# Second block: the main products of the recurrence's gates in three passes from high and low parts; the short convolution's first tap on ScalarE, channel sums shared with GpSimd

## The diff under test

1. The main products of the gates take three `fp32r` passes in place of one float32 product. The corners stay as they were. For this ScalarE copies the eight gate tables (`split_gate`, 128 by 384 each) and the four groups of v (128 by 768 each) into high parts, and GpSimd subtracts them for the low parts (`rest_gate`). These stand between the halves, by the tables `GATE_HI_AFTER` and `GATE_REST_AFTER`.
2. The short convolution's first tap and its copied first column move from VectorE to ScalarE (`short_first`).
3. Of the three `rest_half` that VectorE did beside the recurrence (16, 17, 18), two go to GpSimd.
4. The sum over the eight channel chunks, one reduction on VectorE, becomes four additions, two of them on GpSimd (`CHANNEL_SUMS`).
5. Two copies into X move from after halves 3 and 4 to after halves 0 and 1.

```diff
-REST_LRU, REST_SCAN = (16, 17, 18), (23, 24, 25, 26)
+SHORT_TAPS, SHORT_ADDS = (1, 2, 3, 0), 3
+SHORT_FIRST = {4: (0,), 5: (1,), 6: (2, 3), 7: (4, 5)}
+REST_LRU, REST_SCAN = (18,), (23, 24, 25, 26)
+GATE_UNITS = tuple((gate, g) for g in range(RG) for gate in "ax")
+GATE_HI = GATE_UNITS[:5] + (("v", 0), ("v", 1)) + GATE_UNITS[5:6] + (("v", 2), ("v", 3)) + GATE_UNITS[6:]
+GATE_REST = GATE_UNITS[:6] + (("v", 0), ("v", 1)) + GATE_UNITS[6:] + (("v", 2), ("v", 3))
+GATE_HI_AFTER = {2: GATE_HI[0:1], 3: GATE_HI[1:2], 4: GATE_HI[2:3], 5: GATE_HI[3:4], 6: GATE_HI[4:5], 7: GATE_HI[5:8], 8: GATE_HI[8:11], 9: GATE_HI[11:]}
+GATE_REST_AFTER = {6: GATE_REST[0:1], 7: GATE_REST[1:2], 8: GATE_REST[2:3], 9: GATE_REST[3:4], 10: GATE_REST[4:5], 11: GATE_REST[5:]}
+CHANNEL_SUMS = (16, 21)
...
 GpSimd
+            def rest_gate(gate, g):
+                raw, hi, rest = gate_views(gate, g)
+                pool.wait_ge(operand_hi_ready, GATE_HI.index((gate, g)) + 1)
+                nc.gpsimd.tensor_tensor(rest, raw, hi.bitcast(F32), ALU.subtract).then_inc(pads_rests_ready, 1)
...
+                if n == CHANNEL_SUMS[0]:
+                    pool.wait_ge(lru_ps, RG)
+                    for i in range(2):
+                        pool.wait_ge(tap_step[i], TAPS_A * 2)
+                    link(nc.gpsimd.tensor_tensor(two_sums, CU[:, 0:2, :], CU[:, 2:4, :], ALU.add))
                 if n == REST_LRU[0]:
                     pool.wait_ge(lru_square, RG)
...
+                if n == CHANNEL_SUMS[1]:
+                    for i in range(2):
+                        pool.wait_ge(tap_step[i], TAPS_A * 3)
+                    nc.gpsimd.tensor_tensor(two_sums, two_sums, CU[:, 4:6, :], ALU.add).then_inc(sum_ready, 1)
...
+                for gate, g in GATE_REST_AFTER.get(n, ()):
+                    rest_gate(gate, g)
...
 ScalarE
+            def short_first(pair):
+                act.wait_ge(z_bank_free, Z_BANKS + 2 * (IN2_ORDER.index(C_XB // 2 + pair) + 1))
+                if pair >= 2:
+                    for i in range(2):
+                        act.wait_ge(short_step[i], SHORT_ADDS * (pair - 1))
+                acc = PS[:, B_SHORT + pair % 2, :].rearrange("p (c t) -> p c t", c=2)
+                nc.scalar.activation(acc[:, :, 0:1], VEC[...].unsqueeze(2), ACT.Copy).then_inc(short_first_ps, 1)
+                for i in range(2):
...
+                    nc.scalar.activation(acc[:, i, 1:T], Z[:, Z_XB + n, 0:T - 1], ACT.Identity, scale=CBW[:, tap:tap + 1],
+                                         bias=VEC[:, V_CBB + n:V_CBB + n + 1]).then_inc(short_first_ps, 1)
+
+            def split_gate(gate, g):
...
+                raw, hi, _ = gate_views(gate, g)
+                nc.scalar.activation(hi, raw, ACT.Copy).then_inc(operand_hi_ready, 1)
...
                 take_z(n)
-                if n in (3, 4):
-                    tt = n - 3
+                if n in (0, 1):
+                    tt = n
...
+                for pair in SHORT_FIRST.get(n, ()):
+                    short_first(pair)
                 if n == ACT_H:
                     split_h()
                 if n + HI < IN2_HALVES:
                     split_half(n + HI)
+                for gate, g in GATE_HI_AFTER.get(n, ()):
+                    split_gate(gate, g)
...
 VectorE, short_conv
-                link(nc.vector.tensor_copy(acc[:, :, 0:1], VEC[...].unsqueeze(2)))
-                for step, k in enumerate((1, 2, 3, 0)):
+                for step, k in enumerate(SHORT_TAPS[1:]):
...
-                        if step == 0:
-                            ins = nc.vector.tensor_scalar(acc[:, i, 1:T], Z[:, Z_XB + n, 0:T - 1], ..., ALU.mult, ALU.add)
...
 VectorE, beside the recurrence
-            rest_half(REST_LRU[0])
...
-                if g < 2:
-                    rest_half(REST_LRU[1 + g])
+                if g == 0:
+                    rest_half(REST_LRU[0])
...
-            nc.vector.tensor_reduce(Z[:, Z_GA, :], CU.rearrange("p k t -> p t k"), AX_X, ALU.add).then_inc(sum_ready, 1)
+            dve.wait_ge(sum_ready, 2)
+            link(nc.vector.tensor_tensor(two_sums, two_sums, CU[:, 6:8, :], ALU.add))
+            nc.vector.tensor_tensor(two_sums[:, 0, :], two_sums[:, 0, :], two_sums[:, 1, :], ALU.add).then_inc(sum_ready, 1)
...
 TensorE, the gates
-            pe.wait_ge(bd_loaded, 16 * N_BD)
-            pe.wait_ge(v2_ready, 1)
...
+                pe.wait_ge(pads_rests_ready, 2 + 1 + max(GATE_REST.index((gate, g)) for gate in "axv"))
+                _, v_high, v_low = gate_views("v", g)
...
                         for o in outs:
-                            nc.tensor.matmul(gate_place(g, q + o), bd[:, o, 32 * o:32 * o + P], VB[:, 3 * g + o, :], start=True,
-                                             stop=False, skip_group_check=True)
+                            three_passes(gate_place(g, q + o), [(high[:, o, :], low[:, o, :], v_high[:, o, :], v_low[:, o, :])], True, False)
```

More of the change, by code:

```diff
@@ L127, in build @@
         tri_neg = masks[:, 0, :]
+        masks_at = nc.sbuf_base - 4 * 6 * P
         neg_ones = masks[:, 1, :]
@@ L147, in build @@
         g_first = sb("g_first", [P, D])
+        g_first_at = nc.sbuf_base - 4 * D
         g_last = sb("g_last", [P, D])
@@ L211, in build @@
         BDA_most, BDA_last = gate_table(ga_place[:, 0:BD // RG * 3], 3), gate_table(gb_place[:, BD:BD + BD // RG], 1)
+        two_sums = Z[:, Z_GA:Z_GA + 2, :]
         inv_ln = masks[:, 0:2, :].rearrange("p a b -> p (a b)")
@@ L248, in build, with gate_views @@
         h_hi, h_rest = parts("h_hi", at_chunk(Z_XB), RC, T), parts("h_rest", at_rb, RC, T)
+        unit, step = BD // RG, 192 + 32
+        rest_at = {(gate, g): at_chunk(Z_GB) + 4 * BD if (gate, g) == ("a", RG - 1) else at_chunk({"a": Z_GA, "x": Z_GB}[gate]) + 4 * unit * g
+                   for gate, g in GATE_UNITS}
+        hi_at = {("a", 0): masks_at, ("a", 1): g_first_at, ("a", 2): at_chunk(Z_SB), ("a", 3): at_chunk(Z_SB + 3)}
+        hi_at.update({("x", g): at_chunk(Z_SA) + 4 * 3 * P * g for g in range(RG)})
+        gate_hi = {(gate, g): parts(f"gate_{gate}_hi{g}", hi_at[gate, g], 3, P) for gate, g in GATE_UNITS}
+        gate_rest = {(gate, g): parts(f"gate_{gate}_rest{g}", rest_at[gate, g], 3, step) for gate, g in GATE_UNITS}
+        v_hi, v_rest = parts("v_hi", at_ab, RC, T), parts("v_rest", at_rb, RC, T)
+        def gate_views(gate, g):
+            if gate == "v":
+                rows_ = slice(3 * g, 3 * g + 3)
+                return VB[:, rows_, :], v_hi[:, rows_, :], v_rest[:, rows_, :]
+            at = (rest_at[gate, g] - mem_at) // 4
+            raw = mem[:, at:at + 3 * step].rearrange("p (o n) -> p o n", n=step)
+            return raw[:, :, 0:P], gate_hi[gate, g][:, :, :], gate_rest[gate, g][:, :, 0:P]
         a_hi, a_rest = parts("a_hi", at_chunk(Z_GA), KC, T), parts("a_rest", at_cu, KC, T)
@@ L293, in build @@
         late_hi_ready, late_rest_dve = sem("late_hi_ready"), sem("late_rest_dve")
-        out_hi_ready, out_rest_ready, h_rest_ready = sem("out_hi_ready"), sem("out_rest_ready"), sem("h_rest_ready")
+        operand_hi_ready, out_rest_ready, h_rest_ready = sem("operand_hi_ready"), sem("out_rest_ready"), sem("h_rest_ready")
         in1_hi_ready, in1_rest_ready = sem("in1_hi_ready"), sem("in1_rest_ready")
@@ L299, in build @@
         f_squared, f_hi_ready = sem("f_squared"), sem("f_hi_ready")
-        pads_ready = sem("pads_ready")
+        pads_rests_ready = sem("pads_rests_ready")
         consts = sem("consts")
@@ L335, in build @@
         z_ps, z_bank_free = sem("z_ps"), sem("z_bank_free")
-        sum_ready, v2_ready = sem("sum_ready"), sem("v2_ready")
+        sum_ready, short_first_ps = sem("sum_ready"), sem("short_first_ps")
         lru_ps, lru_gates, lru_input, lru_exp = sem("lru_ps"), sem("lru_gates"), sem("lru_input"), sem("lru_exp")
@@ L620, in _ @@
                 load_z(n)
-            sp.wait_ge(pads_ready, 1)
+            sp.wait_ge(pads_rests_ready, 1)
             for bd, w, g0, g1 in ((BDX, A["w_rg_x_2"], 0, RG), (BDA_most, A["w_rg_a_2"], 0, 3), (BDA_last, A["w_rg_a_2"], 3, RG)):
@@ L707, in _ @@
             link(nc.gpsimd.memset(ga_place, 0.0))
-            nc.gpsimd.memset(gb_place, 0.0).then_inc(pads_ready, 1)
+            nc.gpsimd.memset(gb_place, 0.0).then_inc(pads_rests_ready, 1)
             pool.wait_ge(z_hi_ready, 1)
@@ L714, in _ @@
             ins.then_inc(z_rest_ready, 1)
-            nc.gpsimd.memset(UP[:, :, 0:PAD], 0.0).then_inc(pads_ready, 1)
+            nc.gpsimd.memset(UP[:, :, 0:PAD], 0.0).then_inc(pads_rests_ready, 1)
+            def rest_gate(gate, g):
+                raw, hi, rest = gate_views(gate, g)
+                pool.wait_ge(operand_hi_ready, GATE_HI.index((gate, g)) + 1)
+                nc.gpsimd.tensor_tensor(rest, raw, hi.bitcast(F32), ALU.subtract).then_inc(pads_rests_ready, 1)
             pool.wait_ge(z_rest_ready, 2)
             for n in range(2, IN2_HALVES):
+                if n == CHANNEL_SUMS[0]:
```

(62 more changed lines are left out.)

## The computation

```python
z = jnp.einsum("bsd,de->bse", h, w_in[l]) + b_in[l]
va, ga, xb, gb, sa, sb = jnp.split(z, cuts, axis=-1)      # 1024, 1024, 1536, 1536, 1024, 1024 channels

u = va * jax.nn.sigmoid(ga)
u = causal_depthwise_conv(u, conv_a_w[l], conv_a_b[l])    # 31 taps
u = jax.nn.silu(layer_norm(u, ln_g[l], ln_b[l]))          # mean and variance over the channels
y_a = jnp.einsum("bsc,cd->bsd", u, w_a_out[l])

v = causal_depthwise_conv(xb, conv_b_w[l], conv_b_b[l])   # 4 taps
# rg_lru: r and i = sigmoid of block-diagonal products of v, 16 heads of 96 channels
r = jax.nn.sigmoid(block_diag_linear(v, w_a, b_a))
i = jax.nn.sigmoid(block_diag_linear(v, w_x, b_x))
log_a = -LRU_C * r * jax.nn.softplus(-lam)
a = jnp.exp(log_a)
bterm = jnp.sqrt(-jnp.expm1(2.0 * log_a)) * i * v
# h[t] = a[t] * h[t-1] + bterm[t], then h * gelu(gb) goes through w_b_out
```

## The kernel as it stood

| what | value |
|---|---|
| time, median of 3 runs | 1045.32 us (1043.55 to 1048.36) |
| profiled execution, own time | 1046.53 us |
| profiled execution, span | 1044.8 us |
| TensorE matmul busy | 874.3 us (84%) |
| VectorE busy | 522.1 us (50%) |
| ScalarE busy | 350.3 us (34%) |
| GpSimd busy | 123.6 us (12%) |
| chain of waits, by engine | PE 51%, DMA 31%, DVE 13%, ACT 2% |

### Profiler output for the unedited kernel

The page is one execution under the profiler, slowest core; times in us unless marked ns, Lnnn a source line. Parts: engine busy times, 40 slices in busy tenths (PEclk is TensorE's granted clock), DMA queues, the critical chain, the costliest instruction groups (busy, mean ns, idle before and its releaser), DMA issues.

```text
span 1044.8 us, 18000 instructions
## 1 busy us (share of the span) xinstructions
PE 874.3 (84%) x7847; PEld 708.3 (68%) x7847; DVE 522.1 (50%) x842; ACT 350.3 (34%) x471; POOL 123.6 (12%) x63
## 2 busy tenths in 40 slices
PE   8999988774647646485748999999999999999997
PEld 8998855442424223242424799599999999989985
DVE  4567553230211203130212699999997766544542
ACT  5755111000100000000102654577657455523521
POOL 1052000000000000000010688406010000000000
PEclk9999899986877878786879999999999999999999
DMA  9827979999999999999999555145487644465421
GB/s 340 265 86 317 400 306 427 427 428 425 427 428 428 430 427 428 430 428 428 430 428 390 162 176 194 48 162 161 161 256 247 215 167 164 162 206 197 162 80 41
DMA packets 86624, 299.99 MB, mean 287 GB/s; under 512 B 12265, under 2 KB 50597, under 8 KB 74149
## 3 DMA queue, kind: packets, MB, share of 16 engines
q1 hardware_dynamic: 86421, 299.13, 73.1%
q10 hardware_dynamic: 144, 0.00, 0.0%
HBM read 298.07 MB, written 1.05 MB: 286 GB/s over the span
## 4 chain that ended last, share of the span: by engine, by line
PE 51%; DMA 31%; DVE 13%; issue 2%; ACT 2%; SPq 1%; DVEq 0%; ACTq 0%
DMA mem<-in_w_up 26%; PE PS L1922 12%; PE PS L1923 11%; PE PS L1924 11%; PE PS L2149 8%; DVE PS L1675 7%; PE PS L2162 3%; DMA mem<-in_w_down 2%; DMA mem<-in_w 2%; DVE ring_rest L1650 2%; DMA mem<-in_w_in 1%; PE PS L2133 1%; ACT mlp_hi L1110 1%; PE PS L1896 1%; DVE mem L1738 1%
## 5 line engine op out<-in xcount | busy, mean ns | idle before, releaser
L2149 PE MATMUL PS<-mem 128*32 128x256 f32 x2048 | 157.3, 475 | 139.1 <-DMA mem<-in_w_up 139.1
L2149 PEld LDWEIGHTS PS<-mem 128*32 128x32 f32 x2048 | 84.4, 136 | 213.5 <-issue 145.7
L1924 PE MATMUL PS<-HT_hi,ring_rest 128*128 128x256 f32 x752 | 212.6, 283 | 0.0
L1450 DVE TENSOR_TENSOR mem<-mem,PS 128x128 f32<-128x128 f32 x32 | 12.2, 381 | 265.0 <-ACT mem L888 265.0
L1924 PEld LDWEIGHTS PS<-HT_hi,ring_rest 128*128 128x128 f32 x752 | 143.8, 191 | 0.0
L1922 PE MATMUL PS<-HT_hi,z_hi 128*128 128x256 f32 x432 | 122.6, 284 | 0.2
L1923 PE MATMUL PS<-HT_rest,z_hi 128*128 128x256 f32 x432 | 122.2, 283 | 0.0
L888 ACT ACTIVATE mem<-PS 128x128 f32<-128x128 f32 x32 | 8.9, 279 | 276.1 <-PE PS L2149 276.1
L1813 DVE TENSOR_TENSOR ring_rest<-mem,mlp_hi 128x4096 fp32r<-128x4096 f32 x16 | 70.8, 4424 | 57.0 <-ACT mlp_hi L1110 56.7
L704 POOL TENSOR_TENSOR ring_rest<-mem,z_hi 128x2048 fp32r<-128x2048 f32 x19 | 87.6, 4625 | 88.1 <-DVE mem L1725 46.7
L1675 DVE SCALAR_TENSOR_TENSOR PS<-mem,CAW,PS 128x256 f32<-128x256 f32 x232 | 91.3, 480 | 0.0
(11 more groups left out here) (352 smaller groups left out, 1770.1 us busy)
## 6 DMA issues: line engine op xcount, KB each, us to landing
mem<-in_w_gate SPq DMA_DIRECT2D x32, 2048.0 KB, 16.7
mem<-in_w_up SPq DMA_DIRECT2D x32, 2048.0 KB, 21.0
mem<-in_w_down SPq DMA_DIRECT2D x31, 2048.0 KB, 12.7
mem<-in_w SPq DMA_DIRECT2D x16, 2048.0 KB, 8.4
mem<-in_w_in SPq DMA_DIRECT2D x30, 1024.0 KB, 5.3
mem<-in_w_in SPq DMA_DIRECT2D x4, 2048.0 KB, 19.0
mem<-in_w_b_out SPq DMA_DIRECT2D x4, 1536.0 KB, 8.7
mem<-in_w_out SPq DMA_DIRECT2D x4, 1024.0 KB, 12.0
```

The costliest lines, as they stand in the source:

```text
L1924: ins = nc.tensor.matmul(dst, s_rest, m_hi, start=False, stop=stop and n == len(terms) - 1, skip_group_check=True)
L2149: ins = nc.tensor.matmul(PS[SLOTS * j:SLOTS * (j + 1), bank, 0:2 * F_STRIP].rearrange("p (w n) -> p w n", w=2), xg[:, k, :], w[:, :, k, F_ ...
```

## Forecast, written ahead of the run

The prediction took TensorE and VectorE as tied up to the output projections. A projection ending some 2.5 us earlier and most of a 1.29 us wait removed made 4 us together, forecasting 1041.2 us, range 1038.3 to 1045.0 us.

## Timing with the edit

About level: a run takes 0.25% less time than it did.

| what | before | after |
|---|---|---|
| time, median of 18 runs each | 1045.28 us (1043.55 to 1048.36) | 1042.48 us (1040.93 to 1046.13) |
| ratio, with its 95% interval | | 0.9975 (0.9966 to 0.9984) |
| profiled execution: own time, span | 1046.53, 1044.8 us | 1042.26, 1040.2 us |
| TensorE, VectorE busy | 874.3, 522.1 us | 873.6, 510.2 us |
| ScalarE, GpSimd busy | 350.3, 123.6 us | 362.6, 150.2 us |

A forecast was written before the change was run, and what follows sets the result against it.

The forecast's parts named there:

- TensorE and VectorE are tied at the end of the projection: Before the output projections: TensorE runs almost without a gap, VectorE's work ends last, and TensorE waits 1.29 us for it.
- TensorE's gain from the gates: Gate products on TensorE: three-pass main products, 8.6 us against 13.5 us, estimated to gain 3.5 to 4.5 us with remaining type changes.
- The 4 us: Total gain up to the output projections: projection ending some 2.5 us earlier, plus most of the 1.29 us wait removed.
- moving the short convolution's first taps off VectorE becomes waiting: Before the second long convolution: about 6 us of taps go, but VectorE waits for ScalarE's take of half 9.
- ScalarE's copies push the second long convolution by 2 us: Two parts of v and a gate table, about 2 us, precede ScalarE's take of half 9 and push it later.
- VectorE reaches the end of the recurrence's squares 2.5 us earlier: VectorE's recurrence: two low parts of 2.28 us leave, 4.5 us, less the 2 us push, gives 2.5 us.
- the channel sum falls from 3.87 us to about 1.1: VectorE's sum over channel chunks: a 3.87 us reduction is replaced by additions of about 1.1 us.
- the low parts of the late weights come 2.5 + 2.7 us earlier: VectorE's low parts before the output projections come 2.5 + 2.7 us earlier, removing most of TensorE's 1.29 us wait.
- TensorE stands behind GpSimd at half 19: At half 19 GpSimd waits for the end of VectorE's recurrence squares, and TensorE waits behind GpSimd.
- the projection therefore ends 2.5 us earlier: End of the projection on TensorE: some 2.5 us earlier, following VectorE and GpSimd at half 19.
- the vanished wait: TensorE's 1.29 us wait for VectorE at 772 us, before the output projections, was to go for the most part.
- The slower route: Inserted copies and subtractions delay half 9's take and the long convolutions by 6 us or more, to about 1048 us; chance 0.06 slower by over 0.5%.

## Review

### Why the prediction was right, and which of its terms were wrong

The forecast, a gain of about 4 us with a range of 0.3 to 7 us, was right in direction and range, and its mechanism was right in the main; two of its terms were too large. The main cause of the measured gain is that two tied engines, TensorE and VectorE, were relieved together; neither part alone gives it. The time fell from 1045.28 to 1042.48 us; from the first three-pass matmul of half 1 of the second block's projection to the output projections the traces show 2.50 us less. With the three-pass gates alone, VectorE's work left as it was, this stretch of TensorE's grew by 1.95 us and the kernel took 1047.15 us against 1044.28 us (ratio 1.0031, 1.0014 to 1.0048). With VectorE's relief alone it shrank by 1.21 us, and the time didn't change measurably (1044.28 us for both kernels). With the whole change but the channel sum back as one reduction on VectorE, 1.13 of the 2.50 us were lost again (ratio 1.0001, 0.9989 to 1.0013).

- That TensorE and VectorE are tied at the end of the projection: right. The two runs just told show it, and the 1.29 us that TensorE waited for VectorE's low parts of the late weights is gone in the changed kernel. With the channel sum put back on VectorE as one reduction a wait of 1.33 us came back.
- TensorE's gain from the gates, forecast at 3.5 to 4.5 us: wrong in size, it is 1.93 us. The prediction priced a pass at 0.12 us and allowed too little for the changes between float32 corners and `fp32r` passes. Three passes alone between corners take 0.55 us, six take 0.91, so by the difference three passes cost 0.36 us and each stretch of passes some 0.2 us more. With the nine passes of a gate put together, which halves the number of such stretches, the gates were 1.42 us shorter again. The 4 us did not contain this term, as they went by VectorE's chain; but at its measured size TensorE could not have followed VectorE by the full 2.5 us: its 1.93 us and the 0.15 us that it had stood idle before half 19 make 2.1 us at most (an estimate).
- That moving the short convolution's first taps off VectorE becomes waiting, and that ScalarE's copies push the second long convolution by 2 us: right. VectorE waited 7.25 us for ScalarE's take of half 9, and the convolution started 1.90 us later. With the first taps back on VectorE, in the kernel with the gates' part alone, it started no later (56.15 us from the same point against 56.12), after a wait of 2.11 us.
- That VectorE reaches the end of the recurrence's squares 2.5 us earlier: wrong in size, it was 1.33 us. This is the term of the sum that was mis-sized. What failed is the assumption that half 17's low part costs VectorE nothing once GpSimd makes it. VectorE's first product of two SBUF operands behind the convolutions took 2.11 us and not 0.95, for it ended only 0.8 us after GpSimd's operation. With ScalarE's take moved ahead, VectorE came 1.9 us sooner, the product took 4.13 us, and nothing was gained; with half 17 back on VectorE as well it took 0.96 us, and GpSimd started half 19 0.94 us earlier. In the run with VectorE's relief alone GpSimd's operation of 4.63 us lasted 8.50 us, and VectorE's of 0.96 us lasted 5.27, so that half 19 started no earlier than before the change (122.07 us from the same point against 122.15). By the Trainium skill, page "SBUF — State Buffer", section "Who interferes with whom", a VectorE instruction with two SBUF inputs contends with a GpSimd instruction that reads SBUF, and the port pair that they share is an exclusive lock. These traces agree, in both directions, by the four durations just given.
- That the channel sum falls from 3.87 us to about 1.1, and that the low parts of the late weights come 2.5 + 2.7 us earlier: the first is right (1.1 us), the second came to 4.04 us because of the point before.
- That TensorE stands behind GpSimd at half 19: right, with a wait of 0.83 us after. That the projection therefore ends 2.5 us earlier, and with the vanished wait 4 us: too much. It ended 1.34 us earlier (1.93 from the gates, less about 0.6 as the wait before half 19 grew from 0.15 to 0.83), and 1.16 us came from the vanished wait, 2.50 together. With the take moved ahead and half 17 back on VectorE, TensorE had no wait before half 19, the projection ended 2.06 us earlier than before the change and the output projections began 3.23 us earlier.
- That the gain stays behind it, as TensorE limits there: right to 0.2 us, from the projections to the end the span took 272.75 us before and 272.95 after.
- The slower route, ScalarE's inserted work pushing VectorE's chain to the end, is real, with a push of 1.9 us and not of 6 or more: it is what the gates alone do. In the whole change VectorE's relief pays for it.

So the forecast of 1041.2 us was 1.3 us low. Up to the output projections the traces give 2.50 us for the forecast 4: 1.16 us are missing at the end of the projection (1.34 for 2.5), 0.13 in the vanished wait (1.16 for 1.29), and 0.2 by rounding 2.5 and 1.29 up to 4. The traces give 2.30 us for the whole second block, the timed runs 2.8 with an interval from 1.7 to 3.6, and the first block's length differs by up to 3 us from one execution to the next. What share of the 2.8 us lies outside the second block stays open. Not measured by itself is the earlier place of the two copies into X, which every changed kernel has.

### What to carry to other kernels

When two engines are tied, a saving on one is small or nothing until the other is relieved too, and it can be a loss if its preparation (here ScalarE's copies) stands in front of the other's next input; price each part alone and then together. Work given to GpSimd is not free for VectorE: look where VectorE next combines two SBUF operands, and place GpSimd's operation so that it is over by then. Put products of one type next to each other, where the order of additions into a result allows it; a short stretch of cheaper passes between float32 matmuls loses much of its gain at its ends.

### What the runs showed of the hardware

- A VectorE operation on two SBUF operands of 128 by 768 took 0.95 us, and 2.11, 4.13 or 5.27 us when a GpSimd subtraction from SBUF was under way. In each case it ended 0.8 us behind the end of GpSimd's operation, so it was held until GpSimd had finished, and not slowed in proportion.
- The other way round, a GpSimd subtraction of 4.63 us that was issued while VectorE worked on the first of five such products in a row lasted 8.50 us: by its usual length it got going only when the fifth was over, 3.9 us after its issue (an estimate). In that one case VectorE's next products went ahead of it, though it was issued before them.
- VectorE's taps with one operand in PSUM didn't show it: 46 of them took 18.10 us both before and after, with GpSimd at work beside them, which is 0.39 us each; 58 of them with GpSimd idle took 22.81 us, 0.39 each as well.
- Passes in `fp32r` between float32 matmuls: three took 0.55 us from their start to the next float32 matmul, six took 0.91, nine 1.23 (668.67 to 669.90), against 0.12 us a pass in a long run of them. Each such stretch costs about 0.2 us beyond its passes. A float32 product of the same shape took 0.53 to 0.62 us. The granted clock was 1.00 from 600 to 765 us in all eight kernels, so the difference isn't the clock's.
